# A relative-position bias spread by TensorE and shifted by bits, and nine units of w_up in fp16 halves

**Trace summary.** One profiled execution on the slowest core, in us unless ns is written; L12 is line 12 of the kernel. 1 busy time (PEld: TensorE's weight loads), 2 busy tenths in 40 slices (PEclk: granted clock), 3 DMA queues, 4 the chain that ended last, 5 costly groups with the idle time before them and its releaser, 6 DMA issues.

```text
span 162.6 us, 2182 instructions; the slowest of 8 cores (160.9 to 162.6 us)
## 1 busy us (share of the span) xinstructions
PE 148.4 (91%) x881; PEld 73.1 (45%) x881; DVE 62.7 (39%) x103; ACT 60.4 (37%) x91; POOL 14.3 (9%) x41
## 2 busy tenths in 40 slices
PE   6995969999999999999999989999999999996760
PEld 6993923444444446546653655333334433322110
DVE  4047689997589934894010461000000000000022
ACT  3526599696377665434102121014015620000020
POOL 5511103030005000002001010010000000000000
PEclk9999999999999999999999999999999999999996
DMA  5999999999999999999999999999999999999702
GB/s 187 212 286 325 335 333 343 333 326 271 311 347 337 325 315 343 341 322 337 343 333 341 347 324 331 343 343 320 318 292 306 322 345 316 345 346 299 253 9 65
DMA packets 9090, 49.46 MB, mean 304 GB/s; under 512 B 1023, under 2 KB 1672, under 8 KB 4472
## 3 DMA queue, kind: packets, MB, share of 16 engines
q1 hardware_dynamic: 8840, 48.79, 91.7%
q0 software_dynamic: 160, 0.40, 1.4%
q10 hardware_dynamic: 80, 0.13, 0.2%
HBM read 49.05 MB, written 0.27 MB: 303 GB/s over the span
## 4 chain that ended last, share of the span: by engine, by line
PE 48%; DMA 39%; DVE 5%; ACT 3%; issue 2%; SPq 0%; POOL 0%; POOLq 0%; DVEq 0%; ACTq 0%
DMA weights<-in_w_down_dram 34%; PE psum L783 13%; PE psum L755 11%; DMA hT<-in_w_down_dram 5%; PE psum L773 4%; PE psum L842 4%; PE psum L746 4%; PE psum L739 3%; PE psum L765 2%; PE psum L795 2%; ACT weights L416 2%; DVE weights L575 2%; DVE hT L566 2%; PE psum L815 1%; PE psum L800 1%
## 5 line engine op out<-in xcount | busy, mean ns | idle before, releaser
L977 PE MATMUL psum<-weights,aT 128*64 128x512 f32 x112 | 24.9, 595 | 1.5 <-DMA weights<-in_w_down_dram 1.5
L783 PE MATMUL psum<-weights,hT 128*128 128x512 f16 x96 | 22.3, 379 | 1.8 <-DVE weights L575 1.8
L755 PE MATMUL psum<-hT,weights 128*128 128x512 f16 x96 | 22.0, 379 | 1.7 <-DVE hT L570 1.4
L575 DVE SCALAR_TENSOR_TENSOR weights<-weights,stat 128x512 f16<-128x512 f32 (+2 forms) x17 | 19.9, 1212 | 1.9 <-ACT weights L416 1.7
L719 DVE TENSOR_TENSOR mgg<-psum,rows 128x256 f32<-128x256 f32 x1 | 0.4, 425 | 51.1 <-ACT hidden L445 51.1
L416 ACT ACTIVATE weights<-weights,stat 128x512 f16<-128x512 f32 (+2 forms) x17 | 17.6, 1089 | 6.1 <-DMA weights<-in_w_in_dram 3.3
L977 PEld LDWEIGHTS psum<-weights,aT 128*64 128x64 f32 x112 | 7.8, 137 | 17.6 <-issue 16.0
L755 PEld LDWEIGHTS psum<-hT,weights 128*128 128x128 f16 x96 | 9.2, 98 | 13.2 <-DVE hT L570 1.6
L783 PEld LDWEIGHTS psum<-weights,hT 128*128 128x128 f16 x96 | 9.3, 99 | 12.4 <-issue 2.0
L944 PE MATMUL psum<-weights,aT 128*64 128x512 f32 x64 | 14.5, 595 | 0.0
L746 PE MATMUL psum<-ident 128*128 128x128 f32 x76 | 11.6, 318 | 1.6 <-POOLq L349 1.6
(11 more groups left out here) (141 smaller groups left out, 150.0 us busy)
## 6 DMA issues: line engine op xcount, KB each, us to landing
weights<-in_w_down_dram SPq DMA_DIRECT2D x14, 1024.0 KB, 9.9
weights<-in_w_up_dram SPq DMA_DIRECT2D x12, 1024.0 KB, 22.7
weights<-in_w_in_dram SPq DMA_DIRECT2D x8, 1024.0 KB, 20.0
weights<-in_w_out_dram SPq DMA_DIRECT2D x4, 1024.0 KB, 23.0
x_tok<-in_x_dram SPq DMA_DIRECT2D x4, 512.0 KB, 7.9
hT<-in_w_up_dram SPq DMA_DIRECT2D x2, 1024.0 KB, 19.8
x_tok<-in_w_up_dram SPq DMA_DIRECT2D x2, 1024.0 KB, 20.3
hT<-in_w_down_dram SPq DMA_DIRECT2D x4, 512.0 KB, 7.8
```

The costliest lines, as they stand in the source:

```text
L575: nc.vector.scalar_tensor_tensor(out=in_split(c, part, 1), in0=place(c)[:, in_columns(part)], scalar=g_ws[:, c:c + 1], in1=in_split(c, par ...
L755: ins = nc.tensor.matmul(score_bank(p), w_uqk[:, c, w, 2 * HALF + p * P:2 * HALF + (p + 1) * P], hT[:, :, a, c, :], start=c == 0 and n == ...
L783: ins = nc.tensor.matmul(v_bank(t), hT[:, t, a, c, :], w_v[:, c, w, :], start=c == 0 and n == 0, stop=c == KC - 1 and n == 2)
L977: ins = nc.tensor.matmul(ff_bank[h * TOK:(h + 1) * TOK, :], aT[:, f, :], place(DOWN_PLACE[n])[:, at:at + HALF], start=f == 0, stop=f == NF ...
```

**Old kernel.**

| | before |
|---|---|
| median of 3 runs | 165.82 us (165.2 to 165.9) |
| the profiled execution | 164.64 us, span 162.6 us on its slowest core (160.9 to 162.6) |
| busy | PE 148.4, DVE 62.7, ACT 60.4, POOL 14.3 us |
| DMA | 9090 packets, 49.46 MB, 304 GB/s |
| chain that ended last | PE 48%, DMA 39%, DVE 5%, ACT 3% |

**Task.**

```python
def hybrid_block(x):                                   # x: (1, 512, 1024), float32, 8 heads of 64
    h = rmsnorm(x, g_mix_pre)
    u, q, k, v = split(h @ w_in, [512, 1024, 1536])
    y_pool = rmsnorm(pool_mixer(u, w_pool, pool_scale), g_pool_out)
    # causal attention; the bias of a head depends on the distance alone
    s = q @ k.T / 8 + rel_bias[t5_bucket(q_pos - k_pos), head]      # masked where k_pos > q_pos
    y_attn = rmsnorm(softmax(s) @ v, g_attn_out)
    x = x + rmsnorm(concat([y_pool, y_attn]) @ w_out, g_mix_post)
    h = rmsnorm(x, g_mlp_pre)
    ff = square(relu(h @ w_up)) @ w_down               # 1024 -> 4096 -> 1024
    return x + rmsnorm(ff, g_mlp_post)
```

**Modification.** Two things change. First, the eight bias rows are no longer made as one row per head and sent through DRAM. Sixteen matmuls (the table's column of a head, repeated over 32 rows, against the one-hot rows from the column where these 32 rows begin) put a row of 223 on each of the 128 partitions; what then remains is a shift to the left by the row number modulo 32. ScalarE copies the result from PSUM once, and five steps follow, for the bits 16, 8, 4, 2 and 1 of the row number: ScalarE writes the unshifted tile times "bit not set", VectorE adds the tile shifted by that bit times "bit set". The bits come from the identity matrix. Four of the steps alternate with the splitting of the first four halves of w_up. The DMA issues of GpSimd and the buffer in DRAM are gone. Second, `N_SPLIT` goes from 4 to 9: the five units 4 to 8 of w_up are split too, ten halves of 128x1024, by ScalarE and VectorE between their steps of attention and w_out, and are multiplied in three fp16 passes. One squaring writes to another tile, and the copy of u waits for it.

```diff
@@ -33,6 +33,10 @@
 NEAR = 192
 FAR = SEQ - NEAR
 SPAN = 256
+
+QUAD = 32
+SHIFTS = (16, 8, 4, 2, 1)
+SPREAD = NEAR + sum(SHIFTS)
...
@@ -45,7 +49,7 @@
 N_IN, N_OUT, N_UP, N_DOWN = KC, 4, 16, 16
 
 
-EARLY, N_SPLIT = 4, 4
+EARLY, N_SPLIT = 4, 9
 UP_PLACE = (0, 1, 2, 3, 8, 9, 10, 11, 12, 13, HT, HT + 1, 14, 15, XT, XT + 1)
 OUT_PLACE = (4, 5, 6, 7)
 
@@ -100,7 +104,7 @@
...
-        stat = sb("stat", [P, 80])
+        stat = sb("stat", [P, 96])
 
...
@@ -124,7 +128,7 @@
         junk = hidden[:, :, :].rearrange("p b n -> p (b n)")
 
         gain_rows = spare[0:G_COLUMNS, 0:P]
-        onehot, diag_row = mgg[0:BUCKETS + 1, 0:SPAN], mgg[0:NHEAD, SPAN:2 * SPAN]
+        onehot = mgg[0:BUCKETS + 1, 0:SPAN]
         rel_tab = q_blocks[0:BUCKETS + 1, 0, 0:NHEAD]
 
...
+        has_bit, no_bit = stat[:, 80:80 + len(SHIFTS)], stat[:, 88:88 + len(SHIFTS)]
 
         psum = ctx.enter_context(nc.psum_tensor("psum", [P, 8, HALF], F32))
         bank = [psum[:, i, :] for i in range(8)]
-        rows_dram = nc.dram_tensor("diag_rows_dram", (NHEAD, SPAN), F32, kind="Internal").ap()
+        aT_flat = aT[:, :, :].rearrange("p f t -> p (f t)")
+        shift_a = aT_flat[:, 0:NPAIR * SPREAD].rearrange("p (b n) -> p b n", b=NPAIR)
+        shift_b = aT_flat[:, NPAIR * SPREAD:NPAIR * (2 * SPREAD - SHIFTS[0])].rearrange("p (b n) -> p b n", b=NPAIR)
 
...
...
@@ -202,6 +210,16 @@
 
         def v_bank(t):
             return bank[6 + t % 2]
+
+        def shift_views(i):
+
+            n = SPREAD - sum(SHIFTS[:i + 1])
+            source = (shift_a, shift_b)[i % 2]
+            to = bias[:, :, :] if i == len(SHIFTS) - 1 else (shift_b, shift_a)[i % 2][:, :, 0:n]
+            return source[:, :, 0:n], source[:, :, SHIFTS[i]:SHIFTS[i] + n], to
+
+        def spread_bank(p):
+            return bank[4 + p // 2][:, p % 2 * SPAN:p % 2 * SPAN + SPREAD]
 
         def score_bank(p):
             return bank[p]
@@ -369,16 +387,10 @@
                 link(nc.gpsimd.tensor_scalar(shifted[:, t:t + 1], mean_x[:, t:t + 1], 1.0, EPS, ALU.mult, ALU.add))
                 nc.gpsimd.tensor_tensor(r_x[:, t:t + 1], shifted[:, t:t + 1], nhalf, ALU.pow).then_inc(rx_ready, 1)
 
-            pool.wait_ge(diag_copied, 1)
-            pool.dma_start(rows_dram, diag_row).then_inc(rows_out, 16)
+            pool.wait_ge(spread_copied, 1)
             link(nc.gpsimd.memset(q_blocks[:], 0.0))
             pool.sem_inc(consts, 1)
-            pool.wait_ge(rows_out, 16)
-            for h in range(2):
-                pool.dma_start(bias[h * TOK:(h + 1) * TOK, :, :],
-                               bass.AP(rows_dram.tensor, h * SPAN,
-                                       [[1, TOK], [2 * SPAN, NPAIR], [1, NEAR]])).then_inc(bias_in, 16)
-            pool.wait_ge(bias_in, 32)
+            pool.wait_ge(bias_shifted, len(SHIFTS))
             pool.wait_ge(row_ready, 1)
             for p in range(NPAIR):
                 nc.gpsimd.tensor_tensor(bias[:, p, :], bias[:, p, :], rows[:, R_MASK, FAR:],
@@ -432,6 +444,15 @@
             def probs_turned(p):
                 act.wait_ge(pT_mm, p + 1)
                 nc.scalar.activation(pT[:, p, :], score_bank(p), ACT.Copy).then_inc(pT_ready, 1)
+
+            def keep(i):
+                kept, moved, to = shift_views(i)
+                if i == 0:
+                    act.wait_ge(spread_copied, 1)
+                    act.wait_ge(bits_ready, len(SHIFTS) + 1)
+                else:
+                    act.wait_ge(bias_shifted, i)
+                nc.scalar.activation(to, kept, ACT.Copy, scale=no_bit[:, i:i + 1]).then_inc(kept_ready, 1)
 
             def up_hi(m):
                 act.wait_ge(w_up_in[m // 2], 16)
@@ -460,25 +481,31 @@
             for c in range(1, KC):
                 in_hi(c, "uqk")
                 in_hi(c, "v")
+                if c == 2:
+                    act.wait_ge(spread_mm, 1)
+                    nc.scalar.activation(shift_a, psum[:, 4:6, :].rearrange("p b (h n) -> p (b h) n", n=SPAN)[:, :, 0:SPREAD],
+                                         ACT.Copy).then_inc(spread_copied, 1)
+            keep(0)
             for m in range(4):
                 up_hi(m)
+                keep(m + 1)
             act.wait_ge(x_in[NT - 1], 16)
             for h in range(2):
                 nc.scalar.activation(x_own[h * TOK:(h + 1) * TOK, :], x_tok[P - TOK:, NT - 1, h * HALF:(h + 1) * HALF],
                                      ACT.Copy).then_inc(own_copied, 1)
             act.wait_ge(own_copied, 2)
-            square(0, x_own[:], prob[:, 0, :], 1 / D ** 0.5)
+            square(0, x_own[:], mix[:], 1 / D ** 0.5)
             for m in range(4, 2 * EARLY):
                 up_hi(m)
             act.wait_ge(q_mm, 1)
             nc.scalar.activation(q_tok, q_bank[:, 0:HALF // 2], ACT.Copy, scale=1 / WS / HD ** 0.5).then_inc(q_copied, 1)
             act.wait_ge(u_mm, 1)
+            act.wait_ge(squared, 1)
             nc.scalar.activation(u_tok, u_bank[0:REACH, :], ACT.Copy, scale=1 / WS).then_inc(u_ready, 1)
             for p in range(NPAIR):
                 keys(p)
             values(0)
             values(1)
-            act.wait_ge(squared, 1)
             exponentials(0)
             exponentials(1)
             act.wait_ge(y_pool_scaled, 1)
@@ -488,14 +515,20 @@
             values(2)
             probs_turned(0)
             probs_turned(1)
+            for m in range(8, 12):
+                up_hi(m)
             probs_turned(2)
             values(3)
+            for m in range(12, 16):
+                up_hi(m)
             act.wait_ge(mix_pool_mm, 1)
             act.wait_ge(r_ready, M_POOL + 1)
             nc.scalar.activation(mixp, mix_pool_bank, ACT.Copy, scale=r_row[:, M_POOL:M_POOL + 1]).then_inc(
                 mix_pool_ready, 1)
             act.wait_ge(yT_attn, 1)
             nc.scalar.activation(y_sq, pv_bank[:, 0:HALF // 2], ACT.Square, scale=1 / HALF ** 0.5).then_inc(attn_squared, 1)
+            up_hi(16)
+            up_hi(17)
             act.wait_ge(mix_ready, 1)
             act.wait_ge(squared, 1)
             square(1, mix[:, 0:HALF // 2], prob[:, 0, 0:HALF // 2], 1 / D ** 0.5)
@@ -595,6 +628,12 @@
                 nc.vector.tensor_scalar(prob[:, p, :], prob[:, p, :], row_inv[:, p:p + 1], None,
                                         ALU.mult).then_inc(prob_ready, 1)
 
+            def shift_left(i):
+                kept, moved, to = shift_views(i)
+                dve.wait_ge(kept_ready, i + 1)
+                nc.vector.scalar_tensor_tensor(out=to, in0=moved, scalar=has_bit[:, i:i + 1], in1=to, op0=ALU.mult,
+                                               op1=ALU.add).then_inc(bias_shifted, 1)
+
             def up_lo(m):
                 dve.wait_ge(up_hi_done, m + 1)
                 nc.vector.scalar_tensor_tensor(out=up_split(m, 1), in0=up_raw(m), scalar=WS, in1=up_split(m, 0),
@@ -607,6 +646,11 @@
 
             nc.vector.memset(rows[:, :, :], 0.0).then_inc(rows_clear, 1)
             dve.wait_ge(consts, 1)
+            for i, shift in enumerate(SHIFTS):
+                odd = ident[:, :].rearrange("p (a two w) -> p a two w", two=2, w=shift)[:, :, 1, :]
+                nc.vector.tensor_reduce(has_bit[:, i:i + 1], odd, mybir.AxisListType.XY, ALU.max).then_inc(bits_ready, 1)
+            dve.wait_ge(bits_ready, len(SHIFTS))
+            nc.vector.tensor_scalar(no_bit, has_bit, -1.0, 1.0, ALU.mult, ALU.add).then_inc(bits_ready, 1)
             diagonal(0)
             diagonal(1)
             input_lo(0)
@@ -627,12 +671,11 @@
             in_lo(0, "uq")
             for c in range(1, KC):
                 in_lo(c, "uqk")
-                if c == 1:
-                    dve.wait_ge(diag_mm, 1)
-                    nc.vector.tensor_copy(diag_row, bank[4][0:NHEAD, 0:SPAN]).then_inc(diag_copied, 1)
                 in_lo(c, "v")
             for m in range(4):
+                shift_left(m)
                 up_lo(m)
+            shift_left(4)
             dve.wait_ge(post_in, 7 * 16)
             for i in (R_MASK, R_MIX_POST, R_BOTH, R_MLP_POST):
                 spread_row(i)
@@ -675,13 +718,19 @@
             nc.vector.reciprocal(s_inv, s_own).then_inc(s_ready, 1)
             nc.vector.scalar_tensor_tensor(out=xsg[:], in0=x_own[:], scalar=s_own, in1=xsg[:], op0=ALU.mult,
                                            op1=ALU.mult).then_inc(own_scaled, 1)
+            for m in range(8, 11):
+                up_lo(m)
             dve.wait_ge(pT_mm, NPAIR)
             nc.vector.tensor_copy(pT[:, NPAIR - 1, :], score_bank(NPAIR - 1)).then_inc(pT3_ready, 1)
+            up_lo(11)
             dve.wait_ge(pv_mm, 1)
             dve.wait_ge(pool_squared, 1)
             nc.vector.tensor_tensor(yT[:, NG:, :], by_channel(pv_bank[:, 0:HALF // 2]), gain_of(G_ATTN),
                                     ALU.mult).then_inc(yT_attn, 1)
+            for m in range(12, 16):
+                up_lo(m)
             mean_square(M_ATTN)
+            up_lo(16)
             dve.wait_ge(mix_mm, 1)
```

(18 more changed lines are left out.)

**Predicted.** The prediction took the weight stream as the bound, with TensorE close behind and about even after the change. Removing the copy gave 165.8 - 1.6 = 164.2 us, range 162.8 to 166.0.

**Effect.** Run time went down by 1.0%.

The changed kernel took 163.06, 163.09 and 164.39 us in the runs that are compared, the kernel before 165.16 to 165.90 us (medians 163.1 and 165.2 us): ratio 0.9897, 95% interval 0.9854 to 0.9941. (Some runs of either kernel had pairs of cores at a lower granted clock, two of the changed kernel's here, at 185 us and 0.83 to 0.84, and nearly all on a third chip, at 0.92: no time and no ratio uses them, and where spans of single cores are compared, they are those at full clock.) Beside the kernel before on another chip the same kernel gave 0.9895 (0.9862 to 0.9929), 163.0 against 164.8 us. So the change takes off about 1%, 1.8 to 2.1 us.

A forecast was written before the change was run, and what follows sets the result against it.

The forecast's parts named there:

- What bounds the kernel: Whole kernel: the weight stream bounds it, TensorE close behind; an earlier stream end gains at most TensorE's 2.6 us of waits.
- The price of the copy: Weight stream: removing the copy through DRAM saves 1.2 us by bytes, at most 2.3 us by engine share; 1.6 us taken.
- TensorE's own sum: TensorE: five units save about 2.2 us, against the spread's 1.6 to 3.2 us and attention 0.5 to 1 us later.
- About even: TensorE's balance: it comes out about even, and its 2.6 us of waiting covers the stream's gain.
- five fp16 units: w_up on TensorE: a unit takes 1.4 us in fp16 against 1.8 us in float32; five save about 2.2 us.
- the spread: TensorE, bias rows: 32 added instructions of 223 columns, 3.2 us if overlapping in pairs, 1.6 us in fours, perhaps partly hidden.
- a later attention: Attention: perhaps 0.5 to 1 us later, from ten splits of 1.22 us between its steps on VectorE and ScalarE.
- The way to the slower side: Attention: splits block probability copies and row sums, 4 us late; TensorE bounds w_down, 167 us; chance of slower 0.13.

The follow-up runs named there:

- the bias part alone: The changed kernel with N_SPLIT back at 4 and without the ten extra halves; ratio to the kernel before 0.9954 on one chip, 0.9907 on another.

**Why the prediction was right, and where a term was off.**

**The main cause.** The gain is the copy of the bias rows through DRAM that no longer shares the DMA engines with the weights. In the 11 us in which it ran it moved 0.39 MB and kept 0.62 MB of weights out, 1.9 us of the stream; the last piece of w_down landed at 155.0 us before and 152.6 us after (median of the cores). With the copy alone put back into the changed kernel the gain was gone: on one chip the median span of a core was 161.7 us with it, 161.6 us in the kernel before and 160.2 us in the changed kernel, though TensorE began w_down at 123.5 us with the copy and without it; on another chip, where the changed kernel itself wasn't timed, its ratio to the kernel before was 1.0000 (0.9972 to 1.0028). With the new bias and without the five extra fp16 units the gain was there (0.9907, beside 0.9895 of the whole change on the same chip).

**What bounds the kernel: right.** The forecast was that the stream of weights sets the end and that TensorE has 2.6 us of waits for it to give. The 2.6 us are those of the slowest core; over the eight cores the waits are 0.9 to 2.6 us, median 1.3, so TensorE was nearer to being the bound than the forecast had it. The fp16 units alone, which save TensorE work and leave the stream alone, gave 1.0021 (0.9991 to 1.0050).

**The price of the copy: right within its bounds.** It was put between 1.2 us (its bytes) and 2.3 us (its share of the engines' time), at 1.6 us. The times say 2.1 us on one chip (165.2 to 163.1) and 1.8 us on the other (164.8 to 163.0), the displaced weights 1.6 to 2.2 us, the last landing 2.4 us. So 1.6 us was somewhat low, the bytes alone were too low by every measure, and the share of the engines' time was near, but no upper bound: with the copy put back on the other chip that share was 1.0 to 1.4% a core, 1.6 to 2.3 us, and the weights displaced 2.2 us. Two other loads of 0.39 MB, of rows out of w_in in place of the copy, displaced 0.91 and 0.97 MB of weights, 2.8 and 2.9 us, where their bytes say 1.2 us. The forecast also started from 165.8 us, the median of three runs; with two more it is 165.2 us, so about half of the 1.1 us between the 164.2 us forecast and the 163.1 us measured is in the starting point. The Trainium skill, "DMA: Bandwidth & Descriptors", section Specifications, asks for at least 512 B in a transfer to reach line rate. The copy's runs of 768 B and the loads' rows of 3 KB are above that, and no run here tested shorter ones; what these runs show is that the loads with the longer rows were the dearer ones.

**TensorE's own sum: its direction right, two terms off.** "About even" was made of minus 2.2 us for five fp16 units, plus 1.6 to 3.2 us for the spread, less a part hidden in waits, plus 0.5 to 1 us for a later attention. Measured on the two slowest cores: w_up took TensorE from 96.0 to 124.3 us before and from 97.4 to 123.5 us after, 28.3 against 26.1 us, so minus 2.2 us as forecast. The spread took 1.64 us (32 instructions, 0.05 us each, the price that the forecast gave to four side by side), and the scores began 1.1 us later (66.2 against 65.1 us), so a third of it was hidden. The rest of the 1.4 us by which w_up begins later is attention, 0.3 us, not 0.5 to 1 us: the ten splits of 1.22 us fell almost wholly into idle time of VectorE. Sum: minus 0.8 us, not zero. Over the eight cores the medians say much the same: scores 0.8 us later, w_up 1.1 us later, w_down 1.1 us earlier. The Trainium skill, "TensorEngine Tiling (Array Packing)", section When to Use Tiling, says that a stationary side of 32 columns allows four tiles side by side; the trace agrees: 1.64 us for 32 instructions is 0.05 us each, half of the 0.10 us that 223 columns cost at the rate of the float32 instructions with 64 stationary columns.

**What the forecast left unsaid.** It counted the fp16 units as part of what lets TensorE follow, and they were hardly needed: on the chip where both were timed TensorE waited 0 to 0.5 us for w_down without them and 0.5 to 2.2 us with them, and the time was the same within the intervals. There they buy slack and no time. On a quicker chip, where the kernel before took 163.3 us, the bias part alone gained only 0.5% and TensorE didn't wait at all, so there it had become the bound; the whole change wasn't measured on that chip. On a third chip the whole change itself waited 0.2 us at most, so the fp16 units may have bought time there; the bias part alone wasn't run on it.

**The five shifts.** The forecast gave them no term and no reason for that. They cost VectorE 1.0 us each, and its wait ahead of the query blocks fell from 3.2 to 1.3 us. The masked bias was begun 3.1 us later (53.4 against 50.3 us), still over 10 us before the scores (66.2 us).

**The way to the slower side** was that the splits block attention for 4 us. The delay from attention came to 0.3 us.

**What to carry to other kernels.**

In this kernel, whose DMA engines had no idle time, a small transfer that no engine waited for still cost 1.8 to 2.1 us at the end of the stream. Read such a price from the bytes that the main queue loses while the transfer runs (0.62 MB here), or from its queue's share of the engines, and not from its own bytes (0.39 MB). Pay for its removal with engines that have idle time in that stage: 31 us more of VectorE and ScalarE did not show in the time here. When a change has two parts, time each alone: here, on the chip where the whole, one part and the copy put back ran together, one had the gain and the other only turned work into waiting. And read the waits of all cores: before the change the slowest had 2.6 us of them, twice the median of 1.3 us.

**What the runs showed that I had not expected.**

- A load of 0.39 MB with rows of 3 KB out of w_in cost 2.7 us in the weights' own queue, against 1.2 us by bytes. Through GpSimd's queue it cost the slowest core 2.3 us and the median core 1.6 us more than the copy, of which the weights that it displaced from 30 to 60 us explain 0.4 us. Why is open.
- One core of eight, in one execution, ran some 3.4 us of its last w_down work at half the granted clock (1.2 instead of 2.4 GHz) soon after a wait of 1.70 us, which cost the execution 1.2 to 1.3 us; a core in another execution of the same kernel waited 1.79 us at the same place and kept its clock at 1.00. So being early at the end of a stream isn't quite free of risk, and the length of the wait alone doesn't tell.
